# Spreading the turns of probabilities over the products, earlier gated rows, and the weight scatter on ScalarE

## The diff under test

In the first pair of a head the two turns behind p1 become one, and each later turn moves one product back, the last into the next pair. VectorE's gating of the first sequence's rows moves from the end of its p5 work to right behind the p5 sum, ahead of two sums of weights and a low part. The sixteen small copies that scatter the softmax weights go from VectorE to ScalarE, with a semaphore of their own. In the tail the steps are put in another order, and the split of group 2 moves there.

```diff
 def beside(r):
-        0: {"p1": [("late",), ("turn", 0, 0), ("turn", 0, 1)],
-            "p6": [("weigh", 0, 0), ("turn", 0, 2)],
-            "p2": [("weigh", 0, 1), ("turn", 0, 3)],
-            "p7": [("weigh", 0, 2), ("turn", 1, 0)],
-            "p5": [("weigh", 0, 3), ("gated", 0), ("turn", 1, 1)],
-            "p4": [("weigh", 1, 0), ("turn", 1, 2)],
-            "p3": [("weigh", 1, 1), ("turn", 1, 3), ("score", "s0", 0)]},
-        1: {"p1": [("weigh", 1, 2), ("score", "s0", 1), ("max", 0, 0)],
+        0: {"p1": [("late",), ("turn", 0, 0)],
+            "p6": [("weigh", 0, 0), ("turn", 0, 1)],
+            "p2": [("weigh", 0, 1), ("turn", 0, 2)],
+            "p7": [("weigh", 0, 2), ("turn", 0, 3)],
+            "p5": [("weigh", 0, 3), ("turn", 1, 0)],
+            "p4": [("weigh", 1, 0), ("turn", 1, 1)],
+            "p3": [("weigh", 1, 1), ("turn", 1, 2), ("score", "s0", 0)]},
+        1: {"p1": [("weigh", 1, 2), ("turn", 1, 3), ("score", "s0", 1), ("max", 0, 0)],
...
 def pair_steps(r, order):
-        "p5": [("sum", r, "c22"), ("take", r, "c22"), ("mix", w, "s1"), ("mix", w, "s2"), ("hi", w, "a12"),
+        "p5": [("sum", r, "c22")] + [("gated", 0)] * (r == 0) + [("take", r, "c22"), ("mix", w, "s1"), ("mix", w, "s2"), ("hi", w, "a12"),
                ("hi", w, "s1"), ("hi", w, "s2"), ("lo", w, "a11")],
...
 def last_pair():
-             "p4": [("fetch", 5), ("group", 2)], "p3": []}
+             "p4": [("fetch", 5)], "p3": []}
...
-TAIL = [("late",), ("turn", 0, 0), ("turn", 0, 1), ("fetch", 6), ("part", 0, 0), ("part", 1, 0), ("group", 3),
-        ("weigh", 0, 0), ("turn", 0, 2), ("part", 2, 0), ("group", 4), ("weigh", 0, 1), ("turn", 0, 3), ("part", 3, 0), ("weigh", 0, 2), ("turn", 1, 0),
-        ("part", 4, 0), ("weigh", 0, 3), ("gated", 0), ("own", 0), ("turn", 1, 1), ("group", 5), ("part", 0, 1), ("part", 1, 1),
-        ("weigh", 1, 0), ("turn", 1, 2), ("part", 2, 1), ("weigh", 1, 1), ("turn", 1, 3), ("part", 3, 1), ("group", 7),
-        ("weigh", 1, 2), ("part", 4, 1), ("weigh", 1, 3), ("gated", 1), ("own", 1), ("group", 6)]
+TAIL = [("late",), ("turn", 0, 0), ("fetch", 6), ("part", 0, 0), ("weigh", 0, 0), ("turn", 0, 1), ("group", 2),
+        ("part", 1, 0), ("weigh", 0, 1), ("turn", 0, 2), ("part", 2, 0), ("group", 3), ("weigh", 0, 2), ("turn", 0, 3),
+        ("part", 3, 0), ("weigh", 0, 3), ("gated", 0), ("turn", 1, 0), ("own", 0), ("part", 4, 0), ("part", 0, 1),
+        ("weigh", 1, 0), ("turn", 1, 1), ("group", 4), ("part", 1, 1), ("weigh", 1, 1), ("turn", 1, 2), ("part", 2, 1),
+        ("weigh", 1, 2), ("turn", 1, 3), ("part", 3, 1), ("group", 5), ("weigh", 1, 3), ("gated", 1), ("own", 1),
+        ("part", 4, 1), ("group", 7), ("group", 6)]
...
+            def scatter_weights(h):
+                act.wait_ge(weights_ready, h + 1)
+                for s in range(4):
+                    for d in range(4):
+                        ins = act.activation(wt_blk[32 * s:32 * s + 32, :, d], wt[32 * d:32 * d + 32, 0, :, s], ACT.Copy)
+                ins.then_inc(scattered, 1)
+
             def weigh_probs(h, b):
-                act.wait_ge(weights_ready, h + 1)
+                act.wait_ge(scattered, h + 1)
...
-                chain(dve.tensor_tensor(wt[:, 1], fac[:, 1], den[:, 1], ALU.mult), h, "joint4")
-
-            def scatter_weights():
-                for s in range(4):
-                    for d in range(4):
-                        ins = dve.tensor_copy(wt_blk[32 * s:32 * s + 32, :, d], wt[32 * d:32 * d + 32, 0, :, s])
-                ins.then_inc(weights_ready, 1)
+                dve.tensor_tensor(wt[:, 1], fac[:, 1], den[:, 1], ALU.mult).then_inc(weights_ready, 1)
```

More of the change, by code:

```diff
@@ L245 @@
 CHAIN = ["max00", "max01", "s10", "s11", "gather", "s20", "max10", "s21", "max11", "joint0", "joint1", "joint2",
-         "joint3", "joint4", "gate1a", "gate1b", "gate0a", "gate0b"]
+         "joint3", "gate1a", "gate1b", "gate0a", "gate0b"]
 def is_first(h):
@@ L383, in stage_a @@
         weights_ready = sem("weights_ready")
+        scattered = sem("scattered")
         prob_ready = sem("prob_ready")
@@ L708, in body @@
                         exps(h, s[1], s[2])
+                    elif s[0] == "scatter":
+                        scatter_weights(h)
                     elif s[0] == "weights":
@@ L967, in body @@
                         joint_softmax(h)
-                    elif s[0] == "scatter":
-                        scatter_weights()
                     elif s[0] == "late":
```

## The program it belongs to

```python
def dilated_mixer(h, w_in, w_out):
    proj = h @ w_in
    for g, (window, dil) in enumerate(A_GROUPS):          # 3 groups
        q, k, v = ...                                     # 8 heads of 128
        o, lse = dilated_window_attention(q, k, v, slopes[g], window, dil)
    wts = jax.nn.softmax(jnp.stack(lses), axis=0)
    o = jnp.sum(wts[..., None] * jnp.stack(outs), axis=0)
    y = o.reshape(B, S, A_BRANCH) * jax.nn.silu(gate)
    return y @ w_out

x = x + dilated_mixer(rms_norm(x, norm_g[0]), a_w_in, a_w_out)
```

## The kernel as it stood

| | |
|---|---|
| time of 3 runs | 1738.03 us (1736.54 to 1739.76) |
| the profiled execution | 1738.25 us, span 1736.5 us |
| TensorE matmul busy | 1640.5 us (94%) |
| VectorE / ScalarE / GpSimd busy | 1344.6 us (77%) / 860.1 us (50%) / 526.1 us (30%) |
| granted TensorE clock, 165 to 987 us | 1.00 |
| TensorE busy, 165 to 987 us (six heads) | 802.40 of 822.00 us |
| ScalarE idle ahead of the copy of p1 in the last pair (510.04 us) | 1.98 us |

### Profiler output for the unedited kernel

How to read it: one execution, slowest core, us unless ns; L and a number is a source line. 1 busy time by engine, 2 the same in 40 slices (tenths; PEclk the granted TensorE clock), 3 DMA queues, 4 the chain that set the end, 5 groups by cost and what they waited for, 6 DMA issues and landing times. The chain is left out here.

```text
span 1736.5 us, 26230 instructions
## 1 busy us (share of the span) xinstructions
PE 1640.5 (94%) x8288; PEld 1368.4 (79%) x8288; DVE 1344.6 (77%) x2337; ACT 860.1 (50%) x1791; POOL 526.1 (30%) x411
## 2 busy tenths in 40 slices
PE   3899999999999999999999989999998999999995
PEld 2787887877878878878878778789886888888884
DVE  5788688787787796886887871153997988888988
ACT  4445435444353353353454452132317877777775
POOL 5210110200111111101102022021217777777772
PEclk8999999999999999999999999989999999999998
DMA  4011111111111111111111161021100000000002
GB/s 151 27 51 58 55 62 49 42 61 43 61 47 44 55 61 38 54 61 55 61 49 37 49 230 49 6 89 37 55 0 30 21 27 27 27 27 27 2 11 116
DMA packets 39747, 88.97 MB, mean 51 GB/s; under 512 B 4593, under 2 KB 4721, under 8 KB 39409
## 3 DMA queue, kind: packets, MB, share of 16 engines
q1 hardware_dynamic: 39664, 88.04, 14.9%
HBM read 80.16 MB, written 7.86 MB: 51 GB/s over the span
## 5 line engine op out<-in xcount | busy, mean ns | idle before, releaser
L1071 PE MATMUL bankA<-hT_t,w_high 128*128 128x512 f32 x1280 | 406.0, 398 | 15.8 <-DVE w_low L778 13.7
L1071 PE MATMUL bankA<-hT_b,w_high 128*128 128x512 f32 x960 | 306.1, 400 | 17.9 <-DVE w_low L778 10.8
L1071 PEld LDWEIGHTS bankA<-hT_t,w_high 128*128 128x128 f32 x1280 | 232.2, 189 | 68.4 <-issue 16.6
L539 POOL TENSOR_TENSOR qk<-part,qk 128x512 fp32r<-128x512 f32 x72 | 106.0, 1473 | 566.9 <-ACT qk L663 566.9
L1071 PE MATMUL bankA<-hT_t,w_low 128*128 128x512 f32 x640 | 250.3, 391 | 0.0
L778 DVE TENSOR_TENSOR w_low<-w_low_raw,w_high 128x512 fp32r<-128x512 f32 x240 | 209.0, 902 | 19.3 <-ACT w_high L613 11.1
L1071 PEld LDWEIGHTS bankA<-hT_b,w_high 128*128 128x128 f32 x960 | 175.9, 190 | 52.8 <-DVE w_low L778 16.1
L1071 PE MATMUL bankA<-hT_b,w_low 128*128 128x512 f32 x480 | 189.4, 395 | 0.0
L613 ACT ACTIVATE w_high<-w_low_raw 128x512 fp32r<-128x512 f32 x240 | 143.2, 622 | 87.7 <-PE bankA L1071 52.8
L832 DVE TENSOR_TENSOR part<-bankA,part 128x512 f32<-128x512 f32 x176 | 120.5, 685 | 73.5 <-PE bankA L1071 72.7
L1071 PEld LDWEIGHTS bankA<-hT_t,w_low 128*128 128x128 f32 x640 | 120.4, 188 | 26.6
(11 more groups left out here) (257 smaller groups left out, 3747.1 us busy)
## 6 DMA issues: line engine op xcount, KB each, us to landing
w_low_raw<-a_w_in SPq DMA_DIRECT2D x120, 256.0 KB, 2.9
w_late<-a_w_in SPq DMA_DIRECT2D x40, 256.0 KB, 2.6
X<-x_prompt SPq DMA_DIRECT2D x8, 512.0 KB, 6.7
X<-x_sample SPq DMA_DIRECT2D x8, 512.0 KB, 7.6
bias<-alibi SPq DMA_DIRECT2D x8, 512.0 KB, 4.7
gateT<-b_w_gate SPq DMA_DIRECT2D x8, 512.0 KB, 4.1
raw_o<-b_w_out SPq DMA_DIRECT2D x16, 256.0 KB, 2.7
y_heads<-gate SPq DMA_DIRECT2D x14, 256.0 KB, 2.6
```

Of the source, the lines that this page charges most:

```text
L539: pool.tensor_tensor(lo, src, hi, ALU.subtract).then_inc(qk_lo, 1)
L1071: ins = pe.matmul(ps[:, :], weight(a, w)[:, k * P:(k + 1) * P], tokens(c, o, k), start=(fresh and i == 0), stop=(i == last), skip_group_ch ...
```

## Measured

New time over old: 1.0042, so close to no change.

The changed kernel took 1745.89 us (median of 6 runs, 1744.32 to 1746.41) against 1738.41 us for the kernel before on the same chip: a ratio of 1.0042, 95% interval 1.0029 to 1.0055. It is 7.5 us slower. The profiled execution's span went from 1736.5 to 1744.4 us. VectorE's busy time fell from 1344.6 to 1327.5 us, ScalarE's rose from 860.1 to 887.3 us, TensorE's rose from 1640.5 to 1644.5 us although it runs the same 8288 matmuls.

The account below looks back on a forecast made before the run. TensorE was taken to bound the kernel, so only its waits count: -9.5 - 5 - 2 + 11 = -5.5 us, with the likeliest time set a little above that sum, 1734.0 us, range 1725.0 to 1743.0.

Parts of the forecast that it names:

- The second turn behind p1: First pair of a head: TensorE's wait for VectorE to empty the turn's slot, 9.5 us in eight places, goes.
- Turn (1,0): Moved into p5, behind VectorE's gated rows, sums and low part: ready near 435.5, 1.6 us more per head, 11 in seven.
- The terms that the prediction lists: After the p5 sum at 430.2: waiting 0.5, gated rows 0.7, GpSimd's share 1, three operations of 0.7, turn 0.7.
- Splitting group 2 in the tail: VectorE's split, a 2.8 us wait before the last value turn, moves into the tail: 2 us won.
- The scatter gives 5 us back: Last pair, without VectorE's 2.75 us scatter: 0.7 us back per head if ScalarE's copies fit its idle 2 us.
- the other branch: Sixteen ScalarE copies at 0.2 us each overrun the gap by 1.2 us, turning the -5 into +3.
- The rival that it named for slower: Copies overrun ScalarE's gap and turn (1,0) costs 2 us per head: 1742 us; slower in general had chance 0.21.
- p6 would lose its wait of 1.7 us: Last pair: most of the 13.6 us wait for weight low parts stands at p6, behind the sixteen scatter copies.
- the combine of p6: VectorE's next tight place, at 517.03, also waiting for ScalarE's high part s3: of 1.7 us, 0.7 back per head.

## Review

### Why the prediction was wrong

**The main cause is the scatter on ScalarE.** (A pair's seven products run in the order p1, p6, p2, p7, p5, p4, p3; a turn is a transpose of probabilities on TensorE, and a weighing multiplies them with the values.) Moving only the sixteen copies there made the kernel before 7.2 us slower (1745.92 against 1738.71 us), and with four wide copies of 0.47 us in their place, which leave out the exchange between the blocks of rows, the changed kernel took 1731.98 us instead of 1745.89. Sixteen copies of 32x2 took 3.42 us where ScalarE had about 2 us to spare before it had to copy the result of p1; the high part s3 behind that copy came late, VectorE stood idle 2.52 us for it, and p7 waited 2.2 to 2.4 us in every head for a combine that stands behind two low parts and a reciprocal. Putting one turn back an earlier product won more (9.5 us) than putting the scatter back on VectorE (4.8 us), but the loss at that turn was forecast and set against as much won elsewhere; the loss at the scatter was not.

The steps of the prediction, one by one:

- *The second turn behind p1 waits 9.5 us in eight places, and that wait goes.* Right: 0.4 us was left.
- *Turn (1,0) falls into p5, behind the gated rows, two sums and a low part, and costs 1.6 us more in seven heads, 11 in all.* Right: the wait was 11.6 us, 1.7 each. With the turn put back into p7 the wait was gone and the kernel took 1736.41 us. The size was in part luck. The terms that the prediction lists from the end of the p5 sum at 430.2 us add up to 435.2 and not to its 435.5; against the end of p4 at 433.8 that is a wait of 1.4 us, not 1.6. And one term is missing: the late weight sum also held up ScalarE's high parts, and VectorE stood idle 0.53 us for ScalarE's copy of the turn. The early gated rows are the larger part of the wait: with them back behind the sums 4.0 us were left in seven heads, because VectorE's idle times, 0.50 us for the weighing and 0.53 us for ScalarE, were gone. GpSimd's share was not: it fell on a low part (1.68 us) instead of a weight sum (1.55 us).
- *Splitting group 2 in the tail wins 2 us.* The wait before the last value turn did fall from 2.8 to 0.4 us, but two weighings of the new tail waited 2.4 us for their turns. Together nothing was won.
- *The scatter gives 5 us back, if ScalarE's copies fit into its idle 2 us.* This is the step that failed. The prediction had priced the other branch too, copies of 0.2 us each that overrun the gap by 1.2 us and turn the -5 into +3, and stayed near the branch in which they fit, although sixteen at 0.2 us are 3.2 us for a gap of 2. The copies cost 0.21 us each, they overran by 1.2 us, and the price was +7.2 us instead of +3. The rival that it named for slower, with this overrun and a dearer turn at 1742 us, came nearest to what happened. That p6 would lose its wait of 1.7 us, and that the combine of p6 would be the next tight place with 1.0 us left, was right: 0.9 us per head is what was measured once the copies fitted.
- *Missing in the sum: the clock.* The waits rose from 13.6 us at p6 to 18.1 us at p7, 4.5 us. But with a wait of 2.2 to 2.4 us came some 3 us at a granted clock of 0.50 in four of eight heads of the changed kernel and in five with the scatter moved alone, and such a head took 1.2 to 1.3 us longer. Waits of 1.7 us had no such stretch behind them in any head, so there a wait lengthened by half a microsecond could cost more than its own length. The length of one wait does not settle it: half of the long ones passed at full clock, and in the tail of two other runs (the scatter back on VectorE, and the copies behind the high part) the clock fell about 1.5 us behind a wait of 1.2 us.

The two large effects that the sum held against each other, 9.5 us won at p1 and 11.6 us lost at the second sequence's first weighing, did cancel: with the scatter on VectorE again, the rest of the change took 1741.13 us, 2.6 us above before. The two parts do not add up exactly (7.2 and 2.6 against 7.5 us). The trace with the scatter alone has five heads with a stretch at half clock instead of four, and in the tail a stretch of about 7 us at half clock that begins at the end of the 2.8 us wait for the last value turn, where the changed tail has none. That this makes up the difference was not tried.

In the profiled executions the span rose by 7.9 us, 7.5 of them in the first layer: the second layer's first matmul began at 1136.19 us instead of 1128.67. The waits named here rose from 27.0 us (with a 1.1 us wait of a value turn in the last head, which is gone) to 32.9, and TensorE's busy time in the first layer by 1.9 us. That is less than four slow stretches cost by the heads' lengths (about 5 us): a head without one was busy 118.7 us where it had been 118.9, and the old tail had a stretch of its own at half clock. The rest was not followed up.

### What to carry to other kernels

Before work is moved to an engine that is half idle, look at the one gap that it must fit into and at what stands behind it on that engine: ScalarE was busy 50% of the run, but had 2 us there, and 3.4 us of copies made the next engine wait. Price many tiny operations by a row of the same shape and the same crossing of partitions on that engine, and if none exists, give the worse branch its full chance. When a step is moved one product later, check where it stands on every engine's own list, since the wait that it removes at one product can return at another in the same size.

### What the runs showed of the hardware

- Sixteen ScalarE copies of 32x2, each reading another block of 32 partitions than the copy before it, took 3.42 us, 0.21 each, and one lasts 0.20: they did not overlap. Four copies of 128x2 took 0.47 us with 0.19 for the first, so each further one cost under 0.1 us. The Trainium skill (ScalarE: Activation LUTs, What ACT_TABLE_LOAD costs) gives 186 ns plus 0.833 ns per element for such a copy and an overlap of about 93 ns between neighbours; the wide copies agree with it. By that rule sixteen small ones would take about 1.6 us, an estimate from the page; the trace shows 3.42, and the measurement decides.
- VectorE shows the same: its sixteen copies of 32x2 took 2.75 us, 0.17 each, where one lasts 0.16. The Trainium skill (VectorE: DVE Perf Modes, Two Vector instructions with no wait between them) says, as a model, that an instruction whose block of 32 partitions differs from the one last used waits for all earlier ones; VectorE's rows agree, and ScalarE behaved as if the same held for it, which no run here tested by itself.
- VectorE's sum of two SBUF tensors took 1.55 us beside a GpSimd subtraction that began 0.29 us earlier, and 0.68 us alone; a low part took 1.68 us in the same way and 0.69 alone.
- The granted clock fell to 0.50 at the end of some waits of 2.2 to 2.4 us, or up to 1.6 us behind it, and not at others of the same length in the same run (between two and six of eight in the different runs). Behind waits of 1.7 us in the heads it never fell; behind a wait of 1.2 us in the tail it did in two runs.
